# A single streaming buffer in quarters and a ninth kept strip in a two-layer decoder trunk

### What does this kernel compute?

```python
def gla_mixer(h, w_in, w_alpha, b_alpha, norm_gain, w_out):
    proj = h @ w_in                 # w_in 1024 x 3088: q, k, v, r and a rank-16 gate
    ...
    return o.astype(h.dtype) @ w_out            # 1024 x 1024

def swa_mixer(h, positions, w_in, b_in, q_gain, k_gain, sinks, w_out, b_out):
    proj = h @ w_in + b_in          # w_in 1024 x 1280
    ...
    return o @ w_out + b_out                    # 1024 x 1024

def peer_ffn(h, w_q, sub_keys, u, v):           # by blocks of 128 tokens
    q = (xb @ w_q).reshape(BLK, PEER_HEADS, PEER_QDIM)          # w_q 1024 x 1024
    ...  # 8 heads: top 16 of 128 x 128 experts out of two score vectors
    ue = u[e]                                   # 128 experts for each token
    ve = v[e]
    a = gelu(einsum('thkd,td->thk', ue, xb)) * g
    return einsum('thk,thkd->td', a, ve)
```

### What was edited?

The first nine strips of a layer are kept. The others go through a single buffer of one strip, in four DMAs of two k-tiles each (rows of 2 KB in place of 8 KB), each with its own semaphore, and each issued when TensorE has used that quarter of the strip before. The query projection (the last four strips) goes through its k-tiles quarter by quarter, with its two halves of columns in two PSUM banks. In the opening the first eight streamed strips are loaded into the eight ring slots, which are empty then, without waiting. The load of the keys waits for the output projection. A few places in AT move by one to three beats.

```diff
-RESIDENT = 8
+RESIDENT = 9
+CUTS = 4
+CUT = 8 // CUTS
...
-FREED = ([None, None, None, "r", None, None, None, "y", "pq0", "pq1", "pq2", "pq3"],
-         ["y", "pq0", "pq1", "pq2", "pq3"])
-GAIN_AT = (6, 2)
+DONE = ([None, None, "r", None, None, None, "y", "pq0", "pq1", "pq2", "pq3"],
+        ["pq0", "pq1", "pq2", "pq3"])
+FREED = [[e for event in events for e in [None] * (CUTS - 1) + [event]] for events in DONE]
+GAIN_AT = (4, 1)
...
-KEYS_AT = tuple(f.index("y") + 2 for f in FREED)
+KEYS_AT = (DONE[0].index("y") + 1, 1)
...
-        stream = sb("stream", [P, 2, KT, STRIP])
+        stream = sb("stream", [P, KT, STRIP])
...
+                opening = prep.first and prep.layer == 0
+                if opening:
+                    for n in range(SLOTS):
+                        sp.dma_start(ring[:, n, :], strips[0][RESIDENT + n]).then_inc(ring_loaded[n], 16)
...
-                    if n >= 2:
-                        freed(prep, n - 2)
-                    elif not (prep.first and prep.layer == 0):
-
-                        last = STREAMED[before(prep).layer] - 1
-                        freed(before(prep), last if last % 2 == n else last - 1)
-                    sp.dma_start(stream[:, n % 2].rearrange("p k c -> p (k c)"),
-                                 strips[prep.layer][RESIDENT + n]).then_inc(slot_loaded[n % 2], 16)
                     if n == KEYS_AT[prep.layer]:
 
+                        said_by(sp, "pe", prep, "y")
                         sp.dma_start(keysT, (keys0, keys1)[prep.layer]).then_inc(keys_loaded, 16)
+                    for c in range(CUTS):
+                        if opening and n < SLOTS:
+                            break
+                        if n > (SLOTS if opening else 0):
+                            freed(prep, (n - 1) * CUTS + c)
+                        elif not opening:
+
+                            freed(before(prep), (STREAMED[before(prep).layer] - 1) * CUTS + c)
+                        sp.dma_start(stream[:, c * CUT:(c + 1) * CUT, :].rearrange("p k c -> p (k c)"),
+                                     strips[prep.layer][RESIDENT + n, :, c * CUT * STRIP:(c + 1) * CUT * STRIP])\
+                          .then_inc(slot_loaded[c], 16)
...
+            def query(prep, j):
+
+                n = pq0(prep) + j
+                w = strip(prep, n)
+                for cut in range(CUTS):
+                    cut_loaded(prep, n, cut)
+                    for c in range(2):
+                        for k in range(cut * CUT, (cut + 1) * CUT):
+                            i = pe.matmul(ps[:, 2 + c, (j % 2) * P:(j % 2 + 1) * P], w[:, k, c * P:(c + 1) * P],
+                                          actT[:, k, :], start=(k == 0), stop=(k == KT - 1))
+                    cut_done(n, cut, i)
+                return i
...
                 for k in range(KT):
+                    if k % CUT == 0:
+                        cut_loaded(prep, n, k // CUT)
                     i = pe.matmul(dst, actT[:, k, :], w[:, k, :], start=(k == 0 and bias is None),
                                   stop=(k == KT - 1))
+                    if k % CUT == CUT - 1:
+                        cut_done(n, k // CUT, i)
```

More of the change, by code:

```diff
@@ L205, in slot_uses @@
     def slot_uses(self, n):
-        slot = n % 2
-        per = [(STREAMED[l] + 1 - slot) // 2 for l in (0, 1)]
-        return self.p * per[self.layer] + (n // 2 + 1 + (0 if self.layer == 0 else BLOCKS * per[0]))
+        return self.p * STREAMED[self.layer] + (n + 1 + (0 if self.layer == 0 else BLOCKS * STREAMED[0])) - SLOTS
 def alone(eng, passed):
@@ L316, in build @@
         res_loaded = [sem(f"res_loaded{i}") for i in range(RESIDENT)]
-        slot_loaded = [sem(f"slot_loaded{i}") for i in range(2)]
+        slot_loaded = [sem(f"slot_loaded{c}") for c in range(CUTS)]
+        ring_loaded = [sem(f"ring_loaded{i}") for i in range(SLOTS)]
         strip_used = sem("strip_used")
@@ L407, in before, with in_ring @@
             return Prep(prep.kind, prep.p - 1)
+        def in_ring(prep, n):
+            return prep.first and prep.layer == 0 and RESIDENT <= n < RESIDENT + SLOTS
         def weight(prep, n):
@@ L412, in weight @@
                 return resident[:, n]
-            return stream[:, (n - RESIDENT) % 2]
+            if in_ring(prep, n):
+                return ring[:, n - RESIDENT, :].rearrange("p (k c) -> p k c", k=KT)
+            return stream
         def out0(prep):
@@ L1267, in turn_out @@
                     said_by(act, "pe", prep, f"pq{j}")
-                    say(act.activation(pqT[:, PART * j:PART * (j + 1), :], ps[:, 2 + j % 2, 0:PART * P].rearrange(
-                        "p (h t) -> p h t", h=PART), ACT.Copy))
+                    say(act.activation(pqT[:, PART * j:PART * (j + 1), :], ps[:, 2:4, (j % 2) * P:(j % 2 + 1) * P],
+                                       ACT.Copy))
                 upto = late_from(prep)[1]
@@ L1383, in strip, with cut_loaded, cut_done @@
             def strip(prep, n):
[L1385 to L1389, removed]
-                return weight(prep, n)
+                if n < RESIDENT and prep.first:
+                    pe.wait_ge(res_loaded[n], 16 * (prep.layer + 1))
+                return weight(prep, n)
+            def cut_loaded(prep, n, c):
+                if in_ring(prep, n):
+                    pe.wait_ge(ring_loaded[n - RESIDENT], 16)
+                elif n >= RESIDENT:
+                    pe.wait_ge(slot_loaded[c], prep.slot_uses(n - RESIDENT) * 16)
+            def cut_done(n, c, ins):
+                if n >= RESIDENT and c < CUTS - 1:
+                    used_up(ins)
             def left(prep, n, bank, side):
@@ L1455, in gla @@
                     i = right(prep, 8 + n, two_banks(2, 3)[:, n * STRIP:(n + 1) * STRIP])
-                    if n < 3:
+                    if 8 + n >= RESIDENT and n < 3:
                         used_up(i)
@@ L1578, in select @@
                         said_by(pe, "act", prep, "h2T")
-                    say(left(prep, pq0(prep) + j, 2 + j % 2, 0))
+                    say(query(prep, j))
                     yield at[f"sc{j}"]
```

### What does the profiler show before the change?

How to read it: one execution, slowest core, us unless ns; L and a number is a source line. 1 busy time by engine, 2 the same in 40 slices (tenths; PEclk the granted TensorE clock), 3 DMA queues, 4 the chain that set the end, 5 groups by cost and what they waited for, 6 DMA issues and landing times.

```text
span 2954.9 us, 27833 instructions
## 1 busy us (share of the span) xinstructions
PE 2285.7 (77%) x7308; PEld 1210.5 (41%) x7308; DVE 2185.8 (74%) x5158; ACT 1182.8 (40%) x3443; POOL 1298.0 (44%) x1186
## 2 busy tenths in 40 slices
PE   8678887787877877786887878877788777886667
PEld 6535553354423544242443445433443434432222
DVE  2497778775878767796787876988779776787664
ACT  2144434343443443445344453434534444333333
POOL 0144335453345433444434544444534554255565
PEclk9789899899898989998988988988889998888889
DMA  5499999999999999999999999999999999999998
GB/s 209 170 408 421 406 416 414 421 421 406 403 419 421 421 411 420 401 422 421 415 375 398 421 421 417 367 408 421 422 386 393 404 415 412 381 406 422 422 421 364
DMA packets 164316, 1176.45 MB, mean 398 GB/s; under 512 B 18944, under 2 KB 19200, under 8 KB 22352
## 3 DMA queue, kind: packets, MB, share of 16 engines
q0 software_dynamic: 147456, 1073.81, 88.2%
q1 hardware_dynamic: 16720, 101.03, 8.5%
HBM read 1170.57 MB, written 4.19 MB: 398 GB/s over the span
## 4 chain that ended last, share of the span: by engine, by line
DMA 29%; DVE 16%; PE 15%; issue 8%; ACT 4%; POOL 4%; POOLq 0%; DVEq 0%; ACTq 0%; SPq 0%
DMA ring<-in_uv,pick_now 28%; PE acc L1608 10%; DVE ring L1060 5%; POOL ring L646 4%; PE ps L1408 3%; DVE side L1053 1%; DMA xc<-h 1%; ACT diag L1327 1%; PE ps L1397 1%; DVE arena L939 1%; DVE arena L920 1%; ACT coef L1317 1%; DVE arena L1010 1%; DVE arena L1014 1%; DVE arena L921 1%
## 5 line engine op out<-in xcount | busy, mean ns | idle before, releaser
L1608 PE MATMUL acc<-ring,diag 128*128 128x512 f32 x2988 | 1560.0, 666 | 527.8 <-ACT diag L1327 526.6
L646 POOL DMA_INDIRECT ring<-in_uv,pick_now x1024 | 1238.5, 1209 | 1509.3 <-PE acc L1608 995.3
L1060 DVE CUSTOM_DVE_ANT_0 ring<-ring,h_now 128x1024 f32<-128x1024 f32 x1024 | 1237.3, 1223 | 559.5 <-DMA ring<-in_uv,pick_now 547.9
L1608 PEld LDWEIGHTS acc<-ring,diag 128*128 128x128 f32 x2988 | 589.3, 209 | 1368.0 <-ACT diag L1327 781.8
L1314 ACT ACTIVATE gelu<-dots 128x1 f32<-128x1 f32 x1024 | 206.1, 201 | 1322.1 <-DVE dots L1060 1320.6
L1053 DVE SCALAR_TENSOR_TENSOR side<-ring,coef,side 128x1024 f32<-128x1024 f32 x270 | 345.9, 1281 | 23.5 <-ACT coef L1317 23.5
L1327 ACT ACTIVATE diag<-ident,coef 128x128 f32<-128x128 f32 x747 | 300.0, 402 | 41.0 <-PE acc L1608 16.6
L1317 ACT ACTIVATE coef<-gate,gelu 128x1 f32<-128x1 f32 x1024 | 301.4, 294 | 33.2
L1408 PE MATMUL ps<-resident,actT 128*128 128x256 f32 x768 | 184.9, 397 | 0.0
L1408 PEld LDWEIGHTS ps<-resident,actT 128*128 128x128 f32 x768 | 149.7, 198 | 37.6 <-issue 17.5
L1408 PE MATMUL ps<-stream,actT 128*128 128x256 f32 x576 | 140.7, 403 | 6.2 <-DMA stream<-in_strips 5.5
(11 more groups left out here) (189 smaller groups left out, 1387.0 us busy)
## 6 DMA issues: line engine op xcount, KB each, us to landing
stream<-in_strips SPq DMA_DIRECT2D x68, 1024.0 KB, 9.2
resident<-in_strips SPq DMA_DIRECT2D x16, 1024.0 KB, 10.7
ring<-in_uv,pick_now POOLq DMA_INDIRECT x1024, 12.7
arena<-in_keys SPq DMA_DIRECT2D x8, 512.0 KB, 12.5
xc<-in_x SPq DMA_DIRECT2D x4, 512.0 KB, 6.0
h<-arena SPq DMA_DIRECT2D x4, 512.0 KB, 11.2
xc<-h SPq DMA_DIRECT2D x4, 512.0 KB, 7.8
out<-arena SPq DMA_DIRECT2D x4, 512.0 KB, 9.3
```

Of the source, the lines that this page charges most:

```text
L646: pool.indirect_dma_start(ring[:, i, :], None, tables[layer], bass.IndirectOffsetOnAxis(ap=pick_now[:, half, i:i + 1], axis=0),).then_inc( ...
L1060: dve.tensor_tensor_reduce(ring[:, i, 0:D], ring[:, i, 0:D], h_now[:], 1.0, 0.0, ALU.mult, ALU.add, dots[:, i:i + 1]).then_inc(dotted, 1)
L1608: m = pe.matmul(acc[:, b * 512:(b + 1) * 512], diag[:, i % 4, :], ring[:, i, D + b * 512:D + (b + 1) * 512], start=(r == 0 and i == tensor ...
```

### How fast was the old version?

| | us |
|---|---|
| median of 3 runs (lowest to highest) | 2955.15 (2951.78 to 2957.01) |
| the profiled execution's own time | 2956.67 |
| its span in the profile | 2954.9 |

### What happened to the run time?

Change in run time: +0.84%.

| | before | after |
|---|---|---|
| median, us | 2955.14 | 2980.02 (2979.13 to 2981.49, 4 runs) |
| ratio | | 1.0084, 95% interval 1.0072 to 1.0097 |

The account below looks back on a forecast made before the run. The prediction took the DMA engines to bound the kernel from about 140 us to the end, and summed 2955 - 15 (fewer bytes) - 2 (opening) + 4 (short rows) + 2 (waits) = 2944 us, range 2929 to 2960.

Parts of the forecast that it names:

- DMA sets the time after the opening, and six strips fewer save 15 us: From about 140 us on, bytes set the time; 6.3 MB less beside the gathers at 0.41 TB/s saves 15 us.
- The opening gives 2 us: In the opening, not DMA-bound, strips no longer wait for a buffer; one more kept strip gives some back: -2 us.
- 2 KB rows cost 4 us as overhead: Streamed transfers: some 1,250 packets more per engine and about 150 more DMAs; no row priced them, 4 us allowed.
- A strip takes 9.2 us to land, some uses are 5.5 us apart, gathers in flight hide most of the wait, 2 us in all: At the single buffer, TensorE waits a few us at several strips per stage, mostly hidden by gathers: 2 us allowed.
- The strongest way to the other side: TensorE stalled at the single buffer and the DMA engines dry, 4 us in each of seven stages, 2966 us: Seven streaming stages: ring slots come free late; 28 us lost against 17 gained gives 2966 us; slower had chance 0.18.

### Why was the prediction wrong?

The main cause: the streamed strips came too late for a single buffer, TensorE waited for them, and while it waited it freed no ring slots, so the gathers stopped and the DMA engines, which set the time, ran dry. Stages 0 to 2, beside which a layer-0 block is prepared, became 47 us longer. About 34 us of this is idle time of the DMA engines, 6 us is longer time of the strips' packets, and 7 us longer time of the gathers' packets; the DMA rate fell from 414 to 394 GB/s. In one refill TensorE added nothing to the sum from 724.25 to 737.72 us, GpSimd waited 14.5 us for it, and the DMA rate was 195 and then 45 GB/s in the 7.6 us from 736.4 us on.

The best supported reason for the lateness is the length of the strips' rows. The gathers (8 KB rows) and the strips go through two DMA queues that, when both have work, move similar numbers of packets; 2 KB rows brought the strips 91 GB/s in the trace where 8 KB rows brought 209. TensorE started on the quarters of a strip about 3.2 us apart, and the idle time ahead of its instructions on the streamed strips was 166 us, against 10 us before (weight loads and matmuls both counted).

What the runs show of this, and what they leave open:

- With halves (4 KB rows) in place of quarters (2 KB rows) the changed kernel took 2941.1 us instead of 2980.0, and was faster than the kernel before. The DMA engines idled only 10 us more than before in stages 0 to 2. So the single buffer can be fed in time. Row length and the number of DMAs to a strip changed together here, and no run with a single buffer separates them.
- With only the rows of the strip loads changed to 2 KB in the kernel before (two buffers, one DMA for each strip as before, the strips laid out in HBM for it) it took 2968.3 us against 2954.4, and a strip landed in 16.0 us in place of 9.2. This is the row length alone.
- The same with each strip cut into four DMAs took 2976.7 us. What costs the further 8 us was not tried.
- With whole strips (8 KB rows) in the single buffer it took 2964.7 us, and stages 0 to 2 were still 39 us above before, 33 us of it idle time of the DMA engines. So short rows are not needed to starve a single buffer: asking for a strip only when the last is used up cost as much idle time as the quarters did. TensorE's waits for strips do not rank the kernels: they were 193.8 us here and 166.0 us with quarters, which was the slower.

Point by point:

- *DMA sets the time after the opening, and six strips fewer save 15 us.* Right in stages 3 to 6, beside which a layer-1 block is prepared. There only four strips are streamed for each block, and the four stages became 18.7 us shorter. Three strips fewer are 3.1 MB, 7.8 us at the 405 GB/s of those stages; the other 11 us go with a rate that rose from 405 to 408 GB/s. They do not come with the quarters, as whole strips and halves gained 22.9 and 20.5 us there; what raised the rate was not isolated.
- *The opening gives 2 us.* The first gather came 3.7 us earlier (128.0 against 131.7 us), so this term was right and a little small.
- *2 KB rows cost 4 us as overhead.* Too small, and not the whole effect. In the kernel before with 2 KB rows alone the strips' queue took 9.1% of the run in place of 8.5% for the same 101.03 MB, some 19 us of DMA time for 68 strips; for the 52 strips that the changed kernel streams through its buffer that makes an estimate of some 14 us. The other effect, that the strips' own rate falls from 209 to 91 GB/s, was not priced at all.
- *A strip takes 9.2 us to land, some uses are 5.5 us apart, gathers in flight hide most of the wait, 2 us in all.* This is the step that failed. The waits were not hidden: the DMA engines idled about 34 us more in stages 0 to 2. The landing time was that of a strip with 8 KB rows, but that alone does not explain the miss, as whole strips, which landed in 8.8 us, still left 33 us of idle time. What failed is the hiding: several such refills stand close together in a stage. In stage 1 the DMA engines were still busy in the refill from 677 to 690 us, and ran dry in the one from 726 to 738 us. The trace of before already held the first warning: in it a strip got just half of the DMA rate beside the gathers, by equal numbers of packets.
- *The strongest way to the other side: TensorE stalled at the single buffer and the DMA engines dry, 4 us in each of seven stages, 2966 us.* This is the mechanism that came, in three stages in place of seven, and with 11 to 12 us a stage. It had a chance of less than one in five, and even its price was 14 us short.

A further effect that was not in the sum: TensorE's clock. In the refill shown, the granted clock was 1.00 (2.4 GHz) while four matmuls took 1.13 us, and 0.50 (1.2 GHz) a wait of 1.80 us later, when four took 2.08 us. Over stages 0 to 2 TensorE was busy 889.7 us in place of 864.9 for the same work, at a mean granted clock of 0.89 in place of 0.91; with whole strips and halves the mean stayed at 0.91. How much of the 25 us this cost is not shown; no run separates it from the waits.

The Trainium skill, in "DMA: Bandwidth & Descriptors", section "Queues, rings and completion order", says that each DMA engine goes round robin between the queues that have work, and drains a whole packet, there a group of several descriptors, from one before it switches. The profile counts single rows, and their numbers agree roughly with such turns: 254 against 261, 271 against 263 and 673 against 595 of strips and gathers, with rows of 8, 4 and 2 KB, and 1021 against 849 with one DMA of 2 KB rows.

### What carries over to other kernels?

When a DMA-bound stream and a second queue share the engines, the length of a row in the second queue sets its share: estimate its rate as its row over the sum of both rows (8 and 8 KB: a half; 4 and 8: a third; 2 and 8: a fifth of some 415 GB/s; found were 209, 143, and 91 to 102 GB/s) and set the refill time that follows against the spacing of the uses. Price the rows as well: the strips' queue took 9% more DMA time for the same bytes in rows of 2 KB than in rows of 8 KB. Cutting a load into smaller pieces lets it be asked for earlier and makes its rows shorter, and the two pull against each other; here halves gained 13 us over the kernel before, whole strips lost 11 and quarters lost 25. An engine that waits a few us may still starve the bottleneck, if it is the one that frees its buffers: set the sum of the waits that stand close together in a stage against what is in flight, once. The sum of an engine's waits says little by itself; look at how long the bottleneck sat idle.

### What did the runs show of the hardware that was not expected?

- Two DMA queues with work share roughly by number of packets and not by bytes, for rows of 8, 4 and 2 KB beside gathers of 8 KB rows: 254 to 261, 271 to 263, 673 to 595.
- Rows of 2 KB cost DMA time: with nothing else changed the strips' queue took 125.6 us in stages 0 to 2 for the 47.30 MB that took 114.9 us in rows of 8 KB.
- Strips loaded by four DMAs onto 32 partitions each, with rows of 8 KB, made the kernel take 3185.9 us against 2954.1: the DMA engines' busy share was 1.01 at 369 GB/s in stages 0 to 2, against 1.00 at 414 in the kernel before. Why such transfers are slow was not tried.
